# A trunk of four mixer layers on eight cores: host layout of the weights and the order of the first loads and values

### What is the reference?

```python
for layer in range(DEPTH):
    h = rmsnorm(x, g_norm[layer])
    proj = h @ w_in[layer]                       # 1024 x 9216
    a_u, a_v, a_gate, q, k, v, b_gate, gate_logits = jnp.split(proj, splits, axis=-1)
    y_a = chunked_spatial_gating(gelu(a_u), gelu(a_v), w_s, b_s, g_v) * silu(a_gate)
    y_b = dilated_attention(q, k, v) * silu(b_gate)
    g_a, g_b = jnp.split(sigmoid(gate_logits), 2, axis=-1)
    merged = g_a * (y_a @ w_proj_a[layer]) + g_b * (y_b @ w_proj_b[layer])
    x = x + merged @ w_out[layer]
return rmsnorm(x, g_final)
```

### Which lines change?

Three things are changed. First, the host stores each weight chunk as one run of 1 MB, with 8 KB for each partition (`by_chunk`), and the transfer reads it as 128 lines of 8 KB. What is multiplied stays the same. Second, POOL asks for w0 only when x0a has landed, and for w2 when x1a has; SP asks for x1 when w0 has landed (before: w0 and w1), and for x2 when w2 has (before: w2 and w3). Third, in layer 0 rows 0 to 3 stand ahead of the second statistics on PE, rows 4 to 9 between the second and the third, rows 10 to 12 between the third and the fourth; ACT and DVE follow.

```diff
-        w_in = lambda base, j: d["w_in"][l, :, base + j * WCOLS: base + (j + 1) * WCOLS]
-        sq = lambda name, j: d[name][l, :, j * WCOLS:(j + 1) * WCOLS]
+        w_in = lambda base, j: d["w_in"][l, base // WCOLS + j]
+        sq = lambda name, j: d[name][l, j]
...
+def by_chunk(w):
+
+    n = w.shape[2] // WCOLS
+    return np.ascontiguousarray(w.reshape(NL, 8, 128, n, WCOLS).transpose(0, 3, 2, 1, 4)).reshape(NL, n, 128, 8 * WCOLS)
...
     stats(0, 0, 2)
+    v_rows(0, 0, 4)
     stats(0, 1, 3)
-    v_rows(0, 0, 8)
+    v_rows(0, 4, 10)
     stats(0, 2, 2)
-    v_rows(0, 8, 13)
+    v_rows(0, 10, 13)
     stats(0, 3, 3)
     v_rows(0, 13, 32)
...
     block_squares(0, 0)
     rstd(0, 0)
-    block_squares(0, 1)
+    for ct in range(4):
+        squares(0, 1, ct)
+    v_rows(0, 0, 2)
+    for ct in range(4, 8):
+        squares(0, 1, ct)
+    v_rows(0, 2, 4)
     rstd(0, 1)
-    v_rows(0, 0, 4)
+    v_rows(0, 4, 8)
     block_squares(0, 2)
-    v_rows(0, 4, 8)
+    v_rows(0, 8, 10)
     rstd(0, 2)
-    v_rows(0, 8, 10)
     block_squares(0, 3)
...
     variance(0, 0)
     norm(0, 0)
+    v_rows(0, 0, 4)
     variance(0, 1)
-    norm(0, 1, 0, 4)
-    v_rows(0, 0, 2)
-    norm(0, 1, 4, 8)
-    v_rows(0, 2, 8)
+    norm(0, 1)
+    v_rows(0, 4, 10)
     variance(0, 2)
-    v_rows(0, 8, 10)
     norm(0, 2, 0, 4)
...
-        eng.dma_start(out=m.W[i % NSLOT], in_=w.rearrange("(kt p) f -> p kt f", p=128)).then_inc(sem["w"][i % NSLOT], 16)
+        elif i % 2 == 0:
+            eng.wait_ge(sem["xs"][i], 16)
+        eng.dma_start(out=m.W[i % NSLOT], in_=w.rearrange("p (kt f) -> p kt f", kt=8)).then_inc(sem["w"][i % NSLOT], 16)
...
-        if s == 1:
-            eng.wait_ge(sem["w"][0], 16)
-            eng.wait_ge(sem["w"][1], 16)
-        if s == 2:
-            eng.wait_ge(sem["w"][2], 16)
-            eng.wait_ge(sem["w"][3], 16)
+        if s in (1, 2):
+            eng.wait_ge(sem["w"][2 * s - 2], 16)
```

More of the change, by code:

```diff
@@ L1263, in build @@
     dram("out", [D, S], F32, "ExternalOutput")
-    dram("w_in", [NL, D, 9216], F32, "ExternalInput")
+    dram("w_in", [NL, 36, 128, 8 * WCOLS], F32, "ExternalInput")
     for name in ("w_pa", "w_pb", "w_o"):
-        dram(name, [NL, D, D], F32, "ExternalInput")
+        dram(name, [NL, 4, 128, 8 * WCOLS], F32, "ExternalInput")
     dram("w_s", [NL, 128, 1024], F32, "ExternalInput")
@@ L1329 @@
     shared = {
-        "w_in": f32(w_in), "w_pa": f32(w_proj_a), "w_pb": f32(w_proj_b), "w_o": f32(w_out),
+        "w_in": by_chunk(f32(w_in)), "w_pa": by_chunk(f32(w_proj_a)), "w_pb": by_chunk(f32(w_proj_b)), "w_o": by_chunk(f32(w_out)),
         "w_s": f32(f32(w_s).transpose(0, 3, 1, 2)).reshape(NL, 128, 1024), "bs": np.ascontiguousarray(np.broadcast_to(f32(b_s).reshape(NL, 1, 1024), (NL, 128, 1024))),
```

### What did one profiled run look like?

The page is one execution under the profiler, slowest core; times in us unless marked ns, Lnnn a source line. Parts: engine busy times, 40 slices in busy tenths (PEclk is TensorE's granted clock), DMA queues, the critical chain, the costliest instruction groups (busy, mean ns, idle before and its releaser), DMA issues.

```text
span 3195.0 us, 65885 instructions; the slowest of 8 cores (3184.7 to 3195.0 us)
## 1 busy us (share of the span) xinstructions
PE 3112.8 (97%) x24267; PEld 1788.1 (56%) x24608; DVE 1718.3 (54%) x2781; ACT 1470.4 (46%) x2317; POOL 183.7 (6%) x214
## 2 busy tenths in 40 slices
PE   6999999999999999999999999999999999999998
PEld 4666447444766645744476664664447665465443
DVE  4588324643568822564357872257344886236635
ACT  3488416322268832631227872353132886244213
POOL 0000000000000000000000000000010000000000
PEclk9999999999999999999999999999999999999999
DMA  7645233324554533322455542233345444233236
GB/s 186 122 90 99 47 40 41 40 32 55 105 113 86 97 53 40 41 31 36 60 118 102 102 92 29 39 41 41 40 60 137 90 102 79 34 41 41 27 40 145
DMA packets 414532, 224.85 MB, mean 70 GB/s; under 512 B 174736, under 2 KB 404496, under 8 KB 414224
## 3 DMA queue, kind: packets, MB, share of 16 engines
q0 software_dynamic: 216608, 109.36, 27.0%
q1 hardware_dynamic: 197616, 111.26, 12.5%
HBM read 296.37 MB, written 33.55 MB: 103 GB/s over the span
## 4 chain that ended last, share of the span: by engine, by line
PE 94%; DVE 2%; issue 2%; DMA 2%; ACT 1%; DVEq 0%; POOL 0%; ACTq 0%; SPq 0%; POOLq 0%
PE ps L236 94%; DVE arena L863 1%; DMA arena<-w_in 1%; ACT arena L596 1%; DVE arena L837 0%; DMA arena<-x 0%; POOL arena L1168 0%; DVEq L1284 0%; DVE arena L846 0%; DVEq L857 0%; DVEq L854 0%; ACTq L600 0%; ACTq L793 0%; SPq L1187 0%; DVEq L841 0%
## 5 line engine op out<-in xcount | busy, mean ns | idle before, releaser
L236 PE MATMUL ps<-arena 128*128 128x512 bf16 (+5 forms) x24267 | 3112.8, 292 | 69.9 <-ACT arena L596 37.6
L236 PEld LDWEIGHTS ps<-arena 128*128 128x128 bf16 (+1 forms) x24608 | 1788.1, 101 | 1394.3 <-issue 122.9
L596 ACT ACTIVATE arena<-ps 128x512 bf16<-128x512 f32 (+4 forms) x1600 | 1096.3, 706 | 1436.8 <-PE ps L236 1386.9
L837 DVE TENSOR_TENSOR arena<-ps,arena 128x512 bf16<-128x512 f32 (+2 forms) x768 | 518.6, 688 | 758.7 <-PE ps L236 712.1
L837 DVE TENSOR_TENSOR arena<-arena 128x1024 bf16<-128x1024 bf16 (+4 forms) x1000 | 581.9, 592 | 322.1 <-ACT arena L596 297.9
L596 ACT ACTIVATE arena<-arena 128x512 bf16<-128x512 f32 (+2 forms) x432 | 258.6, 626 | 172.7 <-DVE arena L837 127.5
L1168 POOL DMA_DIRECT2D arena<-w_in x144 | 126.4, 880 | 1920.4 <-PE ps L236 1919.5
L837 DVE TENSOR_TENSOR ps<-ps,arena 128x512 f32<-128x512 f32 x128 | 79.8, 692 | 130.5 <-PE ps L236 130.5
L863 DVE SCALAR_TENSOR_TENSOR arena<-arena 128x512 bf16<-128x512 f32 (+1 forms) x160 | 108.0, 746 | 5.3 <-ACT arena L596 5.3
L913 DVE CAST arena<-ps 128x512 bf16<-128x512 f32 x128 | 88.3, 690 | 39.6 <-PE ps L236 37.7
L881 DVE CAST arena<-ps 128x512 bf16<-128x512 f32 x64 | 43.9, 687 | 113.4 <-PE ps L236 110.3
(11 more groups left out here) (11 smaller groups left out, 34.0 us busy)
## 6 DMA issues: line engine op xcount, KB each, us to landing
arena<-w_in POOLq DMA_DIRECT2D x144, 512.0 KB, 7.2
arena<-vd SPq DMA_DIRECT2D x256, 192.0 KB, 3.9
vd<-arena SPq DMA_DIRECT2D x128, 192.0 KB, 2.0
arena<-w_o POOLq DMA_DIRECT2D x32, 512.0 KB, 6.8
arena<-vd SPq DMA_DIRECT2D x32, 384.0 KB, 6.4
arena<-x SPq DMA_DIRECT2D x8, 1024.0 KB, 12.3
arena<-w_pb POOLq DMA_DIRECT2D x16, 512.0 KB, 5.8
arena<-w_pa POOLq DMA_DIRECT2D x16, 512.0 KB, 5.8
```

The source lines that it names most:

```text
L236: return eng.matmul(out, lhsT=lhsT, rhs=rhs, start=start, stop=stop, skip_group_check=True)
L596: return eng.activation(out=out, in_=in_, func=func, scale=scale)
L837: return eng.tensor_tensor(out=out, in0=a, in1=b, op=op)
```

### What were the times without the change?

| | us |
|---|---|
| median of 3 runs (lowest, highest) | 3195.51 (3194.38, 3199.26) |
| the profiled execution | 3196.52 |
| its span, slowest core (core 0) | 3195.0 |
| spans of the eight cores | 3184.7 to 3195.0 |
| PE busy | 3112.8 (97%) |
| DVE, ACT busy | 1718.3, 1470.4 |

### What happened to the run time?

The kernel needs nearly the same time, 0.27% less.

The changed kernel takes 3187.1 us (median of 5 executions) where the kernel before, measured beside it, takes 3195.5 (median of 6): a ratio of 0.9973, 95% interval 0.9960 to 0.9986. Executions in which one die ran slower at a lower granted clock are left out of every median, range and ratio in this text. The forecast was 3181, a gain of 14.5 us; the gain is 8.4 by the medians and 8.6 by the ratio, so the time is 6 us over the forecast and inside its range of 3173 to 3188. The profiled execution took 3186.2 us. In a second comparison the ratio was 0.9971 (0.9959 to 0.9984).

A forecast was written before the change was run, and what follows sets the result against it. PE, busy 97% of the span, bounds the kernel, so gains come only where it stands still. 3196.5 less 7.6 (lead) less 6.7 (late chunk) is 3182.2 profiled; less 1.0 to the median, 3181 us, range 3173 to 3188.

The forecast's parts named there:

- the two holes: Stretches 0 to 66 us and 85 to 108 us, where PE stands still; the rest was taken as unchanged.
- the lead: How much earlier the fourth variance comes than its former 65.42 us: forecast 7.6 us, at most about 15.
- The chunk at 85 us: PE's wait for w5, 4.3 us, and 2.4 lost at half clock would go: 6.7 us, bounds 0 and 6.7.
- The first value row: Start of row 0, behind the norm of block 0 and w0, w1: forecast 21.4 us, with x0a landing at 7.2.
- Rows 0 to 9: Rows 0 to 3 end at 29.3 us, second statistics at 31.0, row 9 at 43.0; no wait for chunks.
- what is late next: Third statistics: row 7's eviction waits for its buffer until T + 2.8; third variance begins at T + 8.0.
- T: Time the last piece of x, x3b, lands: forecast 43 us, upper end 47.9, lower end 41 or 35.
- a sign of being wrong: At the start of the kernel, x3b landing over 48 us would show the forecast wrong.
- The rule on 512 bytes: Transfers at line rate from 512 bytes: layout gives nothing, T about 47, lead 3.6, time 3185.2 us.
- Only the order counts: Rival, chance 0.13: T about 47.5, lead 3, w5 stays late, wait 0 to 4 us less; 3189 to 3193.
- The early case: Rival, chance 0.22: T 38 or less, lead 12.6 to 15 us, time 3174 to 3176.
- the slower one: Rival, chance 0.07: long pieces move at half rate, T 55, lead -4.4, w5 6 us later; time 3206.

The follow-up runs named there:

- after_again: The changed kernel itself, run again beside other kernels on one chip: 3188.3 us, ratio 0.9971 to the kernel before.
- layout_only: The kernel before with only the weights laid out and read by chunk in long pieces: 3190.4 us, ratio 0.9976.
- order_only: The changed kernel (new order and gates) with weights laid out and read as before: 3193.3 us, ratio 0.9996.
- x3_pool: The changed kernel with POOL, not SP, asking for x3a and x3b behind the landing of w3: 3189.3 us, ratio 0.9976.
- old_gates: The changed kernel with the gates of before, w0 to w3 asked at once: 3193.5 us, ratio 0.9989.
- short_pieces: The kernel before with weights laid out by chunk, but each chunk read in 1,024 pieces of 1 KB: 3197.0 us, ratio 0.9992.
- layout_gates: The changed kernel (new layout and gates) with the order of instructions of before: 3184.2 us, ratio 0.9964 (0.9924 to 1.0004).
- gates_again: New layout and gates with the order of instructions of before, run a second time: 3183.2 us, ratio 0.9963.

### Why was the prediction right or wrong, point by point?

**What bounds the kernel, and where the two holes are: right.** On core 0 the lead is 3.8 us when w4 is asked and 10.5 when w8 is, and both come from these two places. POOL on core 0, before and after, at the issue of w8 and w9:

```profile
144.04 1.75 POOL L1168 DMA_DIRECT2D arena<-w_in  x2 [43.25 <-PE ps L236]
...
133.54 1.05 POOL L1179 DMA_DIRECT2D arena<-w_in  x2 [37.27 <-PE ps L242]
```

The rest of the 14.0 us of this core, 3.5 us, came in small steps further on, which nothing in the prediction explains. Steps of this kind stand between two traces of one kernel too: from w10 to w12 core 7 of the changed kernel took 52.6 us in one profile and 54.1 in the other (after_again).

**The chunk at 85 us: right.** It was expected to be gone and is: behind 70 us PE waits for no chunk of w_in on any core. Two ways lead there. The layout alone takes the wait away (layout_only), and the order and gates alone take it away too, but for 0.3 us on one core (order_only). The price of 6.7 us is what core 0 shows, 10.5 less 3.8. But it was core 0's price: before, PE stood 4.3 us there, 3.3 on core 6, 0.8 to 2.1 on four others (0.8 on core 7), and not at all on cores 2 and 5.

**The first value row: nearly right.** 24.3 us on core 7 against 21.4, and on core 0 it was 22.3 (norm 0 ends 7.8 us behind its variance at 14.44). The step that x0a would land at 7.2 missed: 8.2 on core 0 and 10.1 on core 7. The squares, the variance and the norm behind it took what the rows of before said.

**Rows 0 to 9: two terms too small, which cost nothing.** From row 0 to the second variance 9.7 us were forecast and 11.4 measured on cores 0 and 7: the granted clock was 0.50 for about the first 4 us of the rows, for which the prediction had 0.9 us. And "nothing waits" was not so on cores 1, 3, 5 and 7, where PE stands 0.4 to 1.1 us for w3 (35.7 on core 7, 28 forecast). The hole at the third statistics swallows both.

**The third statistics, "what is late next": right in the mechanism.** ACT stands for the buffer of row 7, and ten buffers take the wait away and 4 to 6 us with it. The formula for the lead, 50.6 - T, comes out as well: T is 47.5 on core 0 and 50.5 on core 7, which makes 3.1 and 0.1; row 23 ended 3.8 and 0.2 us earlier than before on these cores (w4 asked at 81.24 against 85.08, and at 85.60 against 85.80). That it fits so closely is partly luck. Row 7 was evicted at T + 1.3 and T + 1.7 and not at T + 2.8, and the third variance stood at T + 6.9 and T + 7.3 and not at T + 8.0. Against that stands the half clock behind the hole (0.50 from 54 to 58 us on core 7), which the prediction had counted as hidden. One more thing in it was wrong: that the write is late because it stands behind x3 in one queue. Put x3 on another queue and the write is as late (x3_pool). And the fourth variance follows the third after 8.8 us, not 6.8: DVE has the two halves of a norm and two casts ahead of it. PE does not wait for that variance there, so it cost nothing.

**T: this is the step that failed.** 43 was forecast, 47.5 and 50.5 were measured (core 0, core 7). On cores 1, 3, 5 and 7 x3b landed at 49.7 to 50.8, over the 48 that the prediction itself had named as a sign of being wrong. Set beside the chain by hand, core 7 of the changed kernel reads: x0a at 10.1 (7.2 forecast), w0 at 17.3 (13.5), x1a at 25.1 (19), w2 at 32.0 (25), x3b at 50.5 (43). Three us are missing at x0a, and each handover takes 6.9 to 7.8 us and not 5.5 to 6.3. So 7.6 us of lead became 0.2 on the slowest core.

Two things are in this miss. One is the new gates: with the gates of before and all else as in the changed kernel, x3b lands at 46.1 on core 0 and 46.4 on core 7 (old_gates), 1.3 and 4.1 us earlier. The other would be there without them, since 46 is still 3 us over 43. I had set the lower bound from bytes at 335 GB/s, the rate of one stretch; 12 MB between 3.5 and 46.1 us are 295 GB/s (an estimate from these numbers). The upper bound of 47.9, "as now", was no bound: the new gates put transfers that ran together one behind the other, and in a handover there is a time in which little moves. In the slices of core 7 the DMA share is 0.57 between 12 and 14 us, with 57 GB/s. Nor does the sum for T come out as written: 40.5 and half of the 6.9 us between 41 and 47.9 make 44, not 43.

**The slowest core.** All of the working was done on core 0, which happened to be the one with the longest wait for the chunk. What one core can win says little about a maximum over eight; the gain of the whole was 8.4 where that of core 0 was 14.0. That these 14.0 us meet the 14.3 forecast is luck: the lead was half of its forecast, and the steps further on made up for it. The row of spans before, 3184.7 to 3195.0, said so: two cores without the wait lay 8 to 10 us under core 0, and for them only the lead was to be had.

Nor is it always the same core that is slowest. Over the five executions of the changed kernel core 0 took 3181.0, 3180.6, 3180.1, 3185.7 and 3185.6 us. The profiles show what differs: of each two neighbours (cores 0 and 1, 2 and 3, 4 and 5, 6 and 7) one gets its loads later. In the first profile of the changed kernel x3b lands at 47.1 to 47.5 on cores 0, 2, 4 and 6 and at 49.7 to 50.8 on the others; in the second (after_again) cores 0, 3, 5 and 7 are the late ones, at 50.1 to 51.0. A maximum over eight cores always holds a late one. Why the neighbours differ is not shown.

**The rule on 512 bytes.** The prediction weighed what the Trainium skill (DMA: Bandwidth & Descriptors, "Specifications") says of line rate from 512 bytes on; by it the layout would give nothing and the time would be 3185.2. The time came near to that, for another reason. The layout did give something (0.9976 alone), T stayed high for the two reasons above, and pieces that write 512 bytes landed later where other traffic went beside them: w5 at 10.8 to 14.1 us against 9.0 to 11.2 (short_pieces, layout_only). In a quiet stretch the traces nearly agree with the rule: on core 0, near 800 us, a chunk lands 5.4 us after its issue before and 4.9 in the changed kernel, and 0.35 of this half microsecond is POOL's shorter issue.

**What each part was worth.** The layout alone gives 6.1 us by the medians; layout and gates with the order of before give 12.1 and 14.4 (layout_gates, gates_again); with the new order added it is 8.4 and 9.3. So the gates were worth some 6 to 8 us on top of the layout, and the new order took 4 to 5 of them back, because it puts the eviction of row 7 ahead of the squares. The prediction had taken the order to be what makes the lead.

**The rivals.** "Only the order counts" was wrong in its name: the order cost time, and order and gates without the layout gave nothing that can be told (order_only). Its T of 47.5 and lead of 3 were those of core 0, not of core 7 (50.5 and 0.2), and w5 did not stay late. The early case and the slower one did not come. (The chances given for faster add up to 0.84 and not to 0.86, which changes nothing.)

### What carries over to other kernels?

Price a change of the start for every core and take the maximum after it, not the gain of the core that is slowest now. A gate that puts a transfer behind the landing of another costs a handover every time (6.4 to 8.2 us from landing to landing for 1 MB on the eight cores here), so bound the last landing from above by the chain of landings, not by bytes. It can still pay, as it did here, when it keeps first what is needed first. And when work is moved forward, look for the buffers that it needs back: rows made earlier are worth nothing here while the writes that free their buffers come behind the same loads as before.

### What did the runs show of the hardware that was not expected?

Transfers that ran together did not share the engines evenly by bytes. With four chunks in pieces of 8 KB asked beside x in pieces of 2 KB, x0b landed at 24.7 to 25.7 us on the eight cores; with chunks in pieces of 1 KB, at 13.6 to 14.4; and with w0 held back until x0a had landed, at 11.5 to 13.5. The chunks with the longer pieces took the larger share.

A write of 192 KB that had been asked at 33.4 us landed at 50.2. The last piece of x ahead of it on its own queue had landed by 42.7, but a 64 KB load between them landed only at 47.5, and a load on the other queue at 48.0. On all eight cores the first such write landed 0.9 to 1.7 us behind that last load.

Of two neighbouring cores with the same work one had the last piece of x land 2 to 4 us later than the other, in both profiles of the changed kernel; which one it was differed between the two.

POOL needs 0.53 us to issue a chunk of 128 long lines, where it needed 0.88 for 1,024 short ones.
